# Where a feed-forward's output products stand between attention units: in lumps of up to twelve, or one at a time by weight

### What is the reference?

```
h   = rmsnorm(x) * (1 + sc1) + sh1
z   = h @ w_in                       # u, v (gated mixing), c_q, c_kv, k_r (latent attention)
y_a = u * mix(v)                     # 4 groups of 128 channels, in chunks of 128 rows
q   = heads(rmsnorm(c_q) @ w_uq)     # 8 heads of 96, rotary part of 32
k,v = heads(rmsnorm(c_kv) @ w_ukv)
p   = softmax(mask(q @ k.T))         # a chunk of 64 rows sees its own and all earlier chunks
x   = x + g1 * (concat(y_a, p @ v) @ w_out)
h2  = rmsnorm(x) * (1 + sc2) + sh2
x   = x + g2 * ((silu(gate) * up) @ w_ffn_out)   # gate, up = h2 @ w_ffn_in, width 2816
```

### What does the change do?

An entry `o` is now one matmul, named by its chunk, tile and slice `(c, i, j)`. `b_places` gives every entry a weight (1 for an output product, 3 for `t1` and `xs`, 0 for the rest) and puts it into the unit that its share of the summed weight falls on. The order of the entries stays, except that the last chunk of a pass is named apart, so that the loads `xl` of tiles 2 and 3 still stand before the last chunk of pass 1. `ffn_out` issues one matmul with the waits and signals of its place, and `out_add` handles one tile in the unit where that tile's last product stands. The tail after block 8 issues the same products in the same order.

```diff
 def b_entries(n):
-    o = [[("xo", p, 0)] + [("o", p, c) for c in range(4)] for p in range(len(BL[n - 1].passes))] if n else []
+    def chunk(p, c):
+        return [("o", p, (c, i, j)) for i in range(len(BL[n - 1].passes[p][1])) for j in range(*OCH[c])]
+
+    o = [[("xo", p, 0)] + chunk(p, 0) + chunk(p, 1) + chunk(p, 2) for p in range(len(BL[n - 1].passes))] if n else []
+    last = [chunk(p, 3) for p in range(len(o))]
     nx = n + 1 < NBLK
     out = [("xl", 0, 0), ("xl", 1, 0)] if nx else []
-    out += o[0] if o else []
+    out += o[0] + last[0] if o else []
...
+def b_places(n):
+
+    E, NU = b_entries(n), BL[n].NU
+    cost = [{"o": 1, "t1": 3, "xs": 3}.get(e[0], 0) for e in E]
+    total, done, out = sum(cost), 0, [[] for _ in range(NU)]
+    for e, w in zip(E, cost):
+        out[min(NU - 1, done * NU // total)].append(e)
+        done += w
+    return out
+
+
+BE = [b_places(n) for n in range(NBLK)]
 
 
 def b_fill(n, u):
-
-    E, NU = BE[n], BL[n].NU
-    return E[len(E) * u // NU:len(E) * (u + 1) // NU]
+    return BE[n][u]
...
-        def ffn_out(m, p, c):
+        def ffn_out(m, p, x):
+
+            B, (c, i, j) = BL[m], x
+            tts = B.passes[p][1]
+            b, nf, _ = USE["o", m, p, i]
             base, sem, v = ring_at(("o", m, p, c))
             q.wait_ge(sem, v)
-            if p == 0 and c == 0:
+            if j == 0:
                 sf, vf = after(("up", m, NJ - 1))
                 q.wait_ge(sf, vf)
...
+                q.wait_ge(FREE[b], nf)
+            ins = e.matmul(PS[b](0, B.rows, 0, (1, 512)), lhsT=AT(0, 128, j * TB + tts[i] * B.rows, (1, B.rows)),
+                           rhs=FR(0, 128, base + (j - OCH[c][0]) * 512, (1, 512)), start=(j == 0), stop=(j == NJ - 1))
+            if j == NJ - 1:
+                ins.then_inc(FULL[b], 1)
+            elif j == OCH[c][1] - 1 and i == len(tts) - 1:
                 ins.then_inc(S["p_oc"], 1)
...
                 for kind, a, z in b_fill(n, u):
-                    if kind == "o" and z == 3:
-                        out_add(n - 1, a)
+                    if kind == "o" and o_last(z):
+                        out_add(n - 1, a, z[1])
```

More of the change, by code:

```diff
@@ L108, in b_entries, with o_last @@
     out += [("t1", i, 0) for i in range(4)] if nx else []
-    out += o[3] if len(o) > 3 else []
+    out += o[3] + last[3] if len(o) > 3 else []
     return out
-BE = [b_entries(n) for n in range(NBLK)]
+def b_places(n):
[7 more added lines that the diff above has]
+BE = [b_places(n) for n in range(NBLK)]
 def b_fill(n, u):
-    E, NU = BE[n], BL[n].NU
-    return E[len(E) * u // NU:len(E) * (u + 1) // NU]
+    return BE[n][u]
+def o_last(x):
+    return x[2] == NJ - 1
 def psum_plan():
@@ L137, in stage_u, with outs @@
             put(("u", n, c), c % 2)
[L139 to L142, removed]
+    def outs(m, p, x):
+        if o_last(x):
+            put(("o", m, p, x[1]), BL[m].passes[p][2][x[1]])
     for i in range(4):
@@ L206, in psum_plan @@
     for p in range(2):
-        outs(m, p, 3)
+        for i in range(4):
+            outs(m, p, (3, i, NJ - 1))
     return use
@@ L1086, in pe_program @@
             for c in range(4):
-                ffn_out(m, p, c)
+                for i in range(4):
+                    for j in range(*OCH[c]):
+                        ffn_out(m, p, (c, i, j))
     def act_program(e):
@@ L1499, in fill, with out_add @@
                     ffn_mul(n - 1, j)
-        def out_add(m, p):
+        def out_add(m, p, i):
             B = BL[m]
[L1503 to L1507, removed]
-                q.wait_ge(LDO[o % 4], 16 * (o // 4 + 1))
-                e.tensor_tensor(out=xo, in0=PS[b](0, B.rows, 0, (1, 512)), in1=xo, op=ALU.add).then_inc(FREE[b], 1)
+            o = oc_index(m, p, i)
+            b, _, v = USE["o", m, p, i]
+            xo = XO(0, B.rows, (o % 4) * 512, (1, 512))
+            q.wait_ge(FULL[b], v)
+            q.wait_ge(LDO[o % 4], 16 * (o // 4 + 1))
+            e.tensor_tensor(out=xo, in0=PS[b](0, B.rows, 0, (1, 512)), in1=xo, op=ALU.add).then_inc(FREE[b], 1)
         scale_in(0, 0)
@@ L1654, in dve_program @@
         for p in range(2):
-            out_add(m, p)
+            for i in range(4):
+                out_add(m, p, i)
     with st:
```

19 lines of the change are left out of this document (3 added, 16 removed).

### What does the profiler show before the change?

The page is one execution under the profiler, slowest core; times in us unless marked ns, Lnnn a source line. Parts: engine busy times, 40 slices in busy tenths (PEclk is TensorE's granted clock), DMA queues, the critical chain, the costliest instruction groups (busy, mean ns, idle before and its releaser), DMA issues.

```text
span 2919.9 us, 36902 instructions; the slowest of 8 cores (2903.2 to 2919.9 us)
## 1 busy us (share of the span) xinstructions
PE 2198.7 (75%) x10991; PEld 972.8 (33%) x10991; DVE 893.0 (31%) x1181; ACT 1070.4 (37%) x2069; POOL 483.0 (17%) x1013
## 2 busy tenths in 40 slices
PE   5800005365698799889888988898889898999899
PEld 1200003243343344334333533443335233433244
DVE  0125103123633433343333423342334123322221
ACT  0110223222323322532452356236623564357620
POOL 0000004205132014013101500150005000320000
PEclk9855556577899899999999999999999999999999
DMA  6588994645635744763665366546554556345434
GB/s 201 182 238 279 300 271 132 189 160 174 214 121 171 222 172 143 228 217 105 199 193 186 134 192 192 174 135 188 169 176 146 172 164 204 113 153 163 142 130 152
DMA packets 210633, 525.43 MB, mean 180 GB/s; under 512 B 57797, under 2 KB 111621, under 8 KB 202886
## 3 DMA queue, kind: packets, MB, share of 16 engines
q1 hardware_dynamic: 124618, 365.55, 39.2%
q10 hardware_dynamic: 85824, 157.52, 17.0%
HBM read 434.85 MB, written 88.15 MB: 179 GB/s over the span
## 4 chain that ended last, share of the span: by engine, by line
PE 61%; DMA 10%; ACT 6%; issue 6%; DVE 5%; POOL 5%; ACTq 4%; SPq 2%; DVEq 0%; POOLq 0%
PE ps L863 18%; PE ps L882 11%; PE ps L1058 8%; PE ps L1030 6%; PE ps L1075 5%; POOL ST L668 4%; ACT CH L1338 3%; DMA AT<-w_ffn_in 3%; PE ps L793 3%; PE ps L906 2%; ACTq L1172 2%; PE ps L1012 2%; DVE CH L1628 2%; DMA AT<-w_ffn_out 2%; PE ps L847 1%
## 5 line engine op out<-in xcount | busy, mean ns | idle before, releaser
L1338 ACT ACTIVATE CH<-ps 128x512 bf16<-128x512 f32 (+3 forms) x1176 | 575.6, 559 | 402.4 <-PE ps L1030 288.8
L863 PE MATMUL ps<-HF,FR 128*128 128x512 bf16 (+1 forms) x3168 | 665.7, 367 | 18.8 <-DVE UT L1526 8.1
L1058 PE MATMUL ps<-CH,VH 128*128 128x512 bf16 (+1 forms) x1024 | 366.3, 378 | 100.7 <-ACT CH L1338 98.3
L863 PEld LDWEIGHTS ps<-HF,FR 128*128 128x128 bf16 x3168 | 293.6, 101 | 351.3 <-issue 48.4
L1030 PE MATMUL ps<-QT,KH 96*128 96x512 bf16 (+1 forms) x1024 | 362.6, 381 | 43.5 <-DMA KH<-s_k_s 34.8
L882 PE MATMUL ps<-FR,AT 128*128 128x512 bf16 (+1 forms) x1452 | 347.9, 391 | 1.0 <-DVE AT L1493 1.0
L1628 DVE RECIPROCAL CH<-ps 64x512 f32<-64x512 f32 (+1 forms) x72 | 219.2, 3044 | 373.9 <-PE ps L1058 373.0
L1145 ACT ACTIVATE SG<-ps 128x512 f32<-128x512 f32 (+1 forms) x198 | 110.0, 556 | 448.1 <-PE ps L863 440.1
L668 POOL TENSOR_TENSOR ST<-ST,CF 128x1 f32<-128x1 f32 (+5 forms) x181 | 245.6, 1357 | 27.4 <-POOL ST L665 0.9
L1493 DVE TENSOR_TENSOR AT<-ps,SG 128x512 bf16<-128x512 f32 (+1 forms) x198 | 126.5, 639 | 388.3 <-PE ps L863 376.0
L820 PE MATMUL ps<-CB,VG 64*128 64x64 bf16 x8 | 0.9, 224 | 299.4 <-DVE VG L1472 298.6
(11 more groups left out here) (153 smaller groups left out, 2053.4 us busy)
## 6 DMA issues: line engine op xcount, KB each, us to landing
FR<-s_ffn_in SPq DMA_DIRECT2D x99, 1024.0 KB, 5.1
FR<-s_ffn_out SPq DMA_DIRECT2D x64, 768.0 KB, 4.7
FR<-s_ffn_out SPq DMA_DIRECT2D x64, 640.0 KB, 4.5
CH<-x_p ACTq DMA_DIRECT2D x48, 512.0 KB, 5.3
WC<-s_wout SPq DMA_DIRECT2D x9, 2048.0 KB, 8.1
FR<-w_ada SPq DMA_DIRECT2D x11, 1536.0 KB, 8.6
XO<-y_p ACTq DMA_DIRECT2D x64, 256.0 KB, 4.5
y_p<-XO ACTq DMA_DIRECT2D x64, 256.0 KB, 3.7
```

What stands on the lines that cost most here:

```text
L863: ins = e.matmul(PS[b](0, 128, 0, (1, B.NQ)), lhsT=FR(0, 128, base + (j % 2) * 2048 + kc * 256 + part * 128, (1, 128)), rhs=HF(0, 128, kc ...
L1058: ins = e.matmul(PS[b](0, 128, c0, (1, NQ - c0)), lhsT=values(B, h, kt, rk), rhs=CHb(0, rk, pb + s_ * NQ + c0, (1, NQ - c0)), start=(gi == ...
L1338: e.activation(out=CHb(0, rk, B_PT + ((B.u0 + u) % 4) * 512 + c0, (1, ncol)), in_=PS[b](0, rk, c0, (1, ncol)), func=AF.Exp, scale=SCALE).t ...
```

### How long did it take before?

| | us |
|---|---|
| median of 3 runs | 2929.28 |
| lowest, highest | 2926.45, 2934.34 |
| profiled execution, its own time | 2921.4 |
| its span on the slowest core (core 0) | 2919.9 |
| spans of the 8 cores | 2903.2 to 2919.9 |

### What was expected?

The prediction took TensorE, with 61% of the chain that ended last, to bound the kernel. Its terms, -72-14-6-3+9+8+2 = -76 us, took 2929.3 us to 2853 us, range 2815 to 2905.

### Faster or slower?

The kernel now needs 2.6% less time.

| | before | after |
|---|---|---|
| median of the comparison, us | 2931.81 | 2860.55 |
| ratio after to before, 95% interval | | 0.9739 (0.9694 to 0.9784) |
| profiled execution, us | 2921.4 | 2849.58 |
| its span on the slowest core | 2919.9 | 2848.0 (core 6) |
| spans of the 8 cores | 2903.2 to 2919.9 | 2816.1 to 2848.0 |

The changed kernel is faster by 2.6%, 76 us by the ratio; the interval is 63 to 90 us. In some executions, of the kernel before too, one die or both showed a lower granted clock and took longer; these are left out of the ratios, and where that left too few, or a profile was such a one, only the other die's cores are read.

What follows compares the result with a forecast made beforehand.

Steps and rivals of the forecast that it cites:

- likeliest case: The forecast itself: output products spread over the attention units save 76 us, giving 2853 us; chance 0.60.
- Unfilled units: Attention units without output products, where TensorE waits for ScalarE's exponentials or the diagonal's memset: 85 us lost, 13 stay, -72 us.
- Cushion: Two longer units between score and value matmul absorb part of the delays from ScalarE's other work: -14 us.
- stores after a pass: At an output pass's end, ScalarE waits for TensorE's last product and VectorE's addition before storing: +8 us.
- Waits on VectorE: Blocks n = 2 to 7: new waits for sums of squares and for copies behind head 5's reciprocal and multiply: +9 us.
- Keys in n=2: Three waits for keys in block 2, 7.7 us, mostly go because the units before their use last longer: -6 us.
- Unit 0: At a block's start, output products run while TensorE waits for the first exponential: -3 us.
- n=1: Block 1, paced by reciprocals, gains nothing; its third x load moves nearer to its sum of squares: +2 us.
- Clock: TensorE's granted clock in denser attention stages keeps the upper level, as a dense feed-forward stretch reads 1.00: 0 us.
- the exponential that stays in the way: Rival: ScalarE stays nearly level with TensorE in attention, half of the 85 us stays, nothing is cushioned: 2903 us; chance 0.18.
- the falling clock: Rival: with TensorE busy without pauses on eight cores, all stages' granted clock drops: +52 us, 2981 us; chance 0.05.
- Half-rate stretches: Rival: stretches at 1.2 GHz after mid-block stalls shrink too, 25 us more, VectorE 13 more: 2815 us; chance 0.14.

Runs made afterwards that it cites:

- The copies' kernel: Changed kernel with transposes in four units well before head 5 ends and two sums of squares one chunk earlier; 0.964 of the kernel before, by slowest-core medians.
- keys and x loads earlier: Changed kernel with the next head's keys loaded from a head's first unit, and block 1's third and fourth x loads earlier; ratio 0.9747 to the kernel before.
- lumps of four: Changed kernel with four output products in a row in the unit of the first, not singly; ratio 0.9827 to the kernel before.
- all together: Changed kernel with earlier copies, keys and block 1 loads, head 1's preload, block 8's stores later, twenty products in unit 0; ratio 0.9661 to the kernel before.
- half exponentials: Half of each off-diagonal exponential's columns left out, in the kernel before (ratio 0.9833) and in the changed kernel (0.9681), both to the kernel before.

### Why was the prediction right, and where its steps were off?

The forecast of 2853 us, 76 below the kernel before, and its likeliest case hold: 76 us by the ratio (63 to 90), a median of 2860.55 and 2849.58 for the profiled execution. The stages came near as well: n=8 157.2 us where I had 154 to 158, n=7 156.9 (159), n=5 130.6 (128), n=2 90.2 (93), by the table above. By its own steps:

- *Unfilled units*, -72: short gaps fell by 58. The mechanism is as predicted (0.217 us between starts, ScalarE stretched to 0.563). Of its two parts, 49 us off and 36 on the diagonal before 13 that stay, the experiments show 35 and 25 in short gaps. Too small was what stays: 31 us of short gaps, not 13.
- *Cushion*, -14, and *stores after a pass*, +8: the other long gaps lost 27.8 us where I had 11. The cushion seems larger than I took it; no run tells it apart from the rest. The stores at a pass's start cost in block 8, 1.9 to 2.9 us where it was 1.4 to 1.9, 2 us in sum. At the middle pass of blocks 3 to 7 it is 2.2 to 2.9 us where it was 2.1 to 3.5, so the +8 is not seen there, though ScalarE's two stores do take longer in block 5, 1.94 us for 0.83.
- *Waits on VectorE*: seen where I put them, once a block, at 4.3, 4.3, 3.8, 3.0, 2.5 and 1.9 us, 19.8 where I had 13.8. Each is 0.8 to 1.4 us longer than worked out; whether TensorE came earlier or the copies later stays open. The copies' kernel shows that the place decides it.
- *Keys in n=2*, -6: missed. The waits are 6.9 us where they were 8.2. I had reasoned that longer units give the load more time. They did, TensorE came to the three waits 4.3 us later after the issue in sum, but the loads themselves landed 2.9 us later, 6.9, 6.8 and 8.2 us after their issue where it was 5.4, 6.6 and 7.0. Why they were slower was not tried.
- *Unit 0*, -3: 8.9 us, as the start got shorter by about 1.2 us in each block.
- *n=1*, +2: 51.4 where it was 52.7 by cores of one die, 56.1 where it was 57.6 on the slowest. The later x load cost nothing, against my 58 to 62 us.
- *Clock*, 0: the stages n = 2 to 8 are granted 0.85 to 0.97 on core 6, 0.95 at n=5 before and after (0.92 on core 0), so the denser stretches kept their clock. The Trainium skill's rule of 13/16 with three busy cores of a die ("TensorE: Matmul & The Clock Gate", the HAM clock gate) would have made the kernel slower. In the profile of the changed kernel no record of the clock has that level. But it does occur: in the profile of "keys and x loads earlier" the stretch from 1750 to 1850 us is granted 0.78 on all eight cores, with records of 0.8125 (13/16) in it. So one stretch at 1.00, the prediction's case against it, did not show that the level stays away from this kernel.

So errors of 14, 6 and 5 us in one direction (short gaps, HA, keys) met some 17, 7 and 6 in the other (other long gaps, clock, starts): the total is closer than its terms, and that is luck. Of the rivals, the exponential that stays in the way (2903) is refuted by the dense stretch and by the 35 us of short gaps that it no longer costs, the falling clock by the stages' clock. Half-rate stretches did shrink, by 7 us of the 25 in that rival.

### What carries over to other kernels?

Filler work that covers hand-overs between engines belongs in single pieces in every place that has a hand-over: while the engine ahead has the work of two units at most, it can't work in advance, and at n=8 lumps of four left nearly as much in short gaps as lumps of twelve, 20.7 us beside 23.8. After such a change look for the engine that is now late at each fixed meeting point; moving the copies ahead of VectorE's long reciprocal gave another 1%. If filler has to stand in a lump, put it where the engine ahead is busy with something else, such as issuing transfers. Before a load is moved ahead, read what is queued behind it: two loads ahead of four stores made the stores' issue 3.6 to 5.8 us longer and took back what they gave.

### What did the runs show of the hardware?

- Issuing a transfer can take longer with transfers queued ahead of it: the same four stores of 192 KB took 5.17 us of ScalarE's time behind one store, 8.81 to 11.87 behind two loads and that store (11.87 in block 7 of "all together", core 4). Why the time grows was not tried; that the queue takes no more until the earlier transfers have moved on is my reading.
- Half the columns take more than half the time: with half exponentials one of 128x256 takes 0.383 us, where one of 128x512 takes 0.597.
- A long wait costs more than itself: behind the 3.65 us wait of block 4 the matmuls start 0.43 us apart and not 0.217, and moving the copies gave back 7 us of such time beside the waits.
